# A hybrid decoder trunk: order of the first transfers, result in four parts, RWKV preparation without GpSimd

## What was changed

The first transfers are vec, three weight units, the input in four parts, mf, the fourth weight unit, mseq and mg, each with semaphores of its own; TensorE waits for mf; ScalarE splits three weight units, starts on the input as its parts come in, and splits the fourth unit after the sixth tile. The result leaves in four parts, each after its two tiles. In the preparation GpSimd's four products of a tile go to VectorE, the factor 1 + (a-1) k_a is computed by ScalarE as k_a a + (1 - k_a), and the exponential shifted by one token is computed by ScalarE into RA, so that VectorE has one product for it instead of one of 543 columns and two of 8.

```diff
--- before.py
+++ after.py
@@ -188,6 +188,7 @@
         warm = place("warm", [P, 8], F32, [small_at - 32])
         shin = place("shin", [P, NM, NB], F32, [small_at])
         sh_h, sh_l = (place(n, [P, NM, NB], F32R, [w]) for n, w in (("sh_h", small_at + NM * NB * 4), ("sh_l", at[0])))
+        omk = place("omk", [P, NM], F32, [at[0]])
         assert at[0] + NM * NB * 4 <= end
         ps = es.enter_context(nc.psum_tensor("ps", [P, 8, 512], F32))
 
@@ -202,7 +203,8 @@
             return es.enter_context(nc.semaphore(name))
 
 
-        const_in = sem("const_in")
+        vec_in, mf_in, mg_in, eps_set, mg_done = sem("vec_in"), sem("mf_in"), sem("mg_in"), sem("eps_set"), sem("mg_done")
+        h_in = [sem(f"h_in{i}") for i in range(4)]
         raw_in = [sem(f"raw_in{i}") for i in range(4)]
 
         w_hi, w_lo = sem("w_hi"), sem("w_lo")
@@ -258,7 +260,7 @@
             elif part is not None:
                 body(4 * part, False)
             else:
-                groups(sp, name, body, peel_first=(base == 0), begun=begun)
+                groups(sp, name, body, begun=begun)
 
         def split_hi(act, name, u, j):
 
@@ -443,12 +445,16 @@
             for m in range(NM):
                 if q:
                     act.wait_ge(h_upd, 8 * (q // 2 - 1) + m + 1)
+                elif m % 2 == 0:
+                    act.wait_ge(h_in[m // 2], 16)
                 if sett is not None:
                     act.activation(xh[:, 2 * m:2 * m + 2, :], h[:, 2 * m:2 * m + 2, :], ACT.Copy,
                                    scale=v(V_NORM + q * NM + m)).then_inc(x_hi, 1)
                 if 8 * q + m - 1 > 0:
                     act.wait_ge(sq_added, 8 * q + m - 1)
                 act.activation(tb[m % 2][:, :, :], h[:, 2 * m:2 * m + 2, :], ACT.Square).then_inc(sq_ready, 1)
+                if q == 0 and m == 5:
+                    early_hi(act, "ffn0_in", 3)
             norm_act(act, q)
             if sett is None:
                 norm_copy_act(act, q)
@@ -2005,8 +2011,12 @@
                 for par, (dst, bias) in enumerate(((RA, V_W0), (RB, V_A0))):
                     act.wait_ge(R["sg_mm"], past(R["sg_mm"], 2 * m + par + 1))
                     act.activation(wh(dst, m), pair(2 * (m % 2) + par), ACT.Sigmoid, bias=v(bias + m)).then_inc(R["sg_cp"], 1)
+            act.wait_ge(R["kq_rs"], past(R["kq_rs"], 1))
             for m in range(NM):
                 u0, u2, u3, u6 = (t[:, :, :] for t in tmp[m % 2])
+                if m - 1 > 0:
+                    act.wait_ge(R["bo_mm"], past(R["bo_mm"], m - 1))
+                act.activation(u6, wh(RB, m), ACT.Identity, bias=omk[:, m:m + 1], scale=v(V_KA + m)).then_inc(R["ka"], 1)
                 act.wait_ge(R["scan"], past(R["scan"], m + 1))
                 if m - 1 > 0:
                     act.wait_ge(R["k_up"], past(R["k_up"], m - 1))
@@ -2015,6 +2025,12 @@
                     act.wait_ge(R["r_up"], past(R["r_up"], m - 1))
                 act.activation(u0, u2, ACT.Exp, scale=-DECAY).then_inc(R["ex"], 1)
                 act.activation(u3, u2, ACT.Exp, scale=DECAY).then_inc(R["ex"], 1)
+                ra = whole(RA)[:, m, :]
+                act.activation(ra[:, 1:T], flat(tmp[m % 2][1])[:, 0:T - 1], ACT.Exp, scale=-DECAY).then_inc(R["d0"], 1)
+                act.wait_ge(R["d0"], past(R["d0"], 2 * m + 1))
+                for lo, hi, n in ((0, TP, 64), (TP, T, TS)):
+                    first = act.activation(ra[:, lo:hi].rearrange("p (c t) -> p c t", t=n)[:, :, 0], M["ones"][:, 0:8], ACT.Copy)
+                first.then_inc(R["d0"], 1)
                 act.wait_ge(R["ex"], past(R["ex"], 2 * m + 1))
                 ec = flat(tmp[m % 2][0])
                 act.activation(ECE[:, m, 0:8], ec[:, 0:TP].rearrange("p (c t) -> p c t", t=64)[:, :, 63], ACT.Copy)
@@ -2029,6 +2045,7 @@
                 dve.wait_ge(R["a_up"], past(R["a_up"], m + 1))
                 dve.tensor_tensor(wh(BO, m), wh(v_, m), pair(2 + m % 2), ALU.mult).then_inc(R["bo_up"], 1)
             dve.wait_ge(R["kq_rt"], past(R["kq_rt"], 1))
+            dve.tensor_scalar(omk[:, :], vec[:, V_KA:V_KA + NM], -1.0, 1.0, ALU.mult, ALU.add)
             dve.reciprocal(tb[2][0:16, :, :], tb[2][0:16, :, :]).then_inc(R["kq_rs"], 1)
             for m in range(NM):
                 dve.wait_ge(R["kq_bc"], past(R["kq_bc"], m + 1))
@@ -2047,38 +2064,24 @@
                                            ALU.mult, ALU.add).then_inc(R["scan"], 1)
                 if m:
                     bonus(m - 1)
-                if m - 1 > 0:
-                    dve.wait_ge(R["bo_mm"], past(R["bo_mm"], m - 1))
-                dve.tensor_scalar(u6, wh(RB, m), -1.0, v(V_KA + m), ALU.add, ALU.mult).then_inc(R["ka"], 1)
                 dve.wait_ge(R["ka"], past(R["ka"], m + 1))
-                dve.scalar_tensor_tensor(wh(k_, m), u6, 1.0, wh(k_, m), ALU.add, ALU.mult).then_inc(R["kp"], 1)
+                dve.tensor_tensor(wh(k_, m), u6, wh(k_, m), ALU.mult).then_inc(R["kp"], 1)
+                dve.tensor_tensor(wh(RB, m), wh(BO, m), wh(RB, m), ALU.mult).then_inc(R["b1"], 1)
                 dve.wait_ge(R["kp"], past(R["kp"], m + 1))
                 dve.scalar_tensor_tensor(u6, wh(r_, m), v(V_RK + m), wh(k_, m), ALU.mult, ALU.mult).then_inc(R["rkk"], 1)
-                dve.wait_ge(R["ex"], past(R["ex"], 2 * m + 1))
-                dve.wait_ge(R["scan"], past(R["scan"], m + 1))
-                ra, kk = whole(RA)[:, m, :], whole(BO)[:, m, :]
-                dve.scalar_tensor_tensor(ra[:, 1:T], kk[:, 1:T], -1.0, flat(t0)[:, 0:T - 1], ALU.mult, ALU.mult).then_inc(R["d0"], 1)
-                dve.wait_ge(R["d0"], past(R["d0"], m + 1))
-                for lo, hi, n in ((0, TP, 64), (TP, T, TS)):
-                    first = dve.tensor_scalar(ra[:, lo:hi].rearrange("p (c t) -> p c t", t=n)[:, :, 0],
-                                              kk[:, lo:hi].rearrange("p (c t) -> p c t", t=n)[:, :, 0], -1.0, None, ALU.mult)
-                first.then_inc(R["a_up"], 1)
+                dve.wait_ge(R["d0"], past(R["d0"], 2 * m + 2))
+                dve.scalar_tensor_tensor(wh(RA, m), wh(BO, m), -1.0, wh(RA, m), ALU.mult, ALU.mult).then_inc(R["a_up"], 1)
+                dve.wait_ge(R["ex"], past(R["ex"], 2 * m + 2))
+                dve.wait_ge(R["b1"], past(R["b1"], m + 1))
+                dve.tensor_tensor(wh(RB, m), wh(RB, m), u3, ALU.mult).then_inc(R["b2"], 1)
+                dve.wait_ge(R["rkk"], past(R["rkk"], m + 1))
+                dve.tensor_tensor(wh(k_, m), wh(k_, m), u3, ALU.mult).then_inc(R["k_up"], 1)
+                dve.tensor_tensor(wh(r_, m), wh(r_, m), u0, ALU.mult).then_inc(R["r_up"], 1)
             bonus(NM - 1)
 
         def prep_pool(pool):
             pool.wait_ge(x_lo, 8 * SETS["wo"])
             make_halves(pool)
-            for m in range(NM):
-                u0, u2, u3, u6 = (t[:, :, :] for t in tmp[m % 2])
-                pool.wait_ge(R["ka"], past(R["ka"], m + 1))
-                pool.tensor_tensor(wh(RB, m), wh(BO, m), wh(RB, m), ALU.mult).then_inc(R["b1"], 1)
-                pool.wait_ge(R["ex"], past(R["ex"], 2 * m + 2))
-                pool.wait_ge(R["b1"], past(R["b1"], m + 1))
-                pool.tensor_tensor(wh(RB, m), wh(RB, m), u3, ALU.mult).then_inc(R["b2"], 1)
-                pool.wait_ge(R["rkk"], past(R["rkk"], m + 1))
-                pool.tensor_tensor(wh(k_, m), wh(k_, m), u3, ALU.mult).then_inc(R["k_up"], 1)
-                pool.tensor_tensor(wh(r_, m), wh(r_, m), u0, ALU.mult).then_inc(R["r_up"], 1)
-
 
         def rt(t, c, g, nt):
             return whole(t)[:, 4 * g:4 * g + 4, TP:T]
@@ -2722,15 +2725,22 @@
 
         block = es.enter_context(nc.Block())
 
-        def consts(e):
-            e.wait_ge(const_in, 16 * 7)
+        def h_part(t, i):
+
+            return t[:, 4 * i:4 * i + 4, :]
 
         @block.sync
         def _(sp):
-            for t, n in ((vec, "vec"), (mf, "mf"), (mseq, "mseq"), (mg_f, "mg")):
-                sp.dma_start(t[:], a[n]).then_inc(const_in, 16)
-            sp.dma_start(h[:, :, :], a["xT"]).then_inc(const_in, 16)
-            load_units(sp, "ffn0_in")
+            sp.dma_start(vec[:], a["vec"]).then_inc(vec_in, 16)
+            for j in range(3):
+                sp.dma_start(raw[j][:, 0:NM * P], a["w8"][j]).then_inc(raw_in[j], 16)
+            for i in range(4):
+                sp.dma_start(h_part(h, i), h_part(a["xT"], i)).then_inc(h_in[i], 16)
+            sp.dma_start(mf[:], a["mf"]).then_inc(mf_in, 16)
+            sp.dma_start(raw[3][:, 0:NM * P], a["w8"][3]).then_inc(raw_in[3], 16)
+            sp.dma_start(mseq[:], a["mseq"]).then_inc(mg_in, 16)
+            sp.dma_start(mg_f[:], a["mg"]).then_inc(mg_in, 16)
+            load_units(sp, "ffn0_in", begun=True)
             load_units(sp, "ffn0_out")
             gdn_sp(sp)
             load_units(sp, "ffn1_in")
@@ -2740,20 +2750,25 @@
             rwkv_sp(sp)
             load_units(sp, "ffn3_in")
             load_units(sp, "ffn3_out")
-            sp.wait_ge(h_upd, 8 * 6)
```

(28 more changed lines are left out.)

## The computation

```python
def rwkv_mixer(x, shift_prev, s0, ...):
    ...
    logw = -softplus(-(w0 + tanh(xw @ w1) @ w2)) - 0.5
    a = sigmoid(a0 + (xa @ a1) @ a2)
    kk = l2_normalize(heads(k * k_k))
    k = k * (1.0 + (a - 1.0) * k_a)
    y, s = rwkv7_recurrence(heads(r), exp(-exp(heads(logw))), heads(k), heads(v), -kk, kk * heads(a), s0)
    ...
    bonus = sum(heads(r) * heads(k) * r_k, axis=-1, keepdims=True) * heads(v)
    ...

def trunk(h, ...):
    for i in range(DEPTH):
        h = h + 0.5 * rms_norm(swiglu(rms_norm(h, ng[0]), ...), ng[1])
        u = rms_norm(h, ng[2])
        out = gdn_mixer(u, ...) if i % 2 == 0 else rwkv_mixer(u, ...)
        h = h + rms_norm(out, ng[3])
        h = h + 0.5 * rms_norm(swiglu(rms_norm(h, ng[4]), ...), ng[5])
    return h, ...
```

## The kernel as it stood

| | |
|---|---|
| median of 3 runs | 2990.75 us (2989.24 to 2994.31) |
| profiled execution | 2988.54 us, span 2986.5 us |
| TensorE matmul busy | 2697.8 us (90%) |
| VectorE, ScalarE, GpSimd busy | 1173.6, 857.1, 1073.7 us |
| share of the chain that ended last | TensorE 78%, VectorE 6%, GpSimd 2%, ScalarE 1%, DMA 1% |
| first matmul | 21.82 us |
| RWKV preparation, first scan to recurrence | 2127.16 to 2197.74 us |
| last update of h ends | 2979.46 us |

### Its profile

How to read it: one execution, slowest core, us unless ns; L and a number is a source line. 1 busy time by engine, 2 the same in 40 slices (tenths; PEclk the granted TensorE clock), 3 DMA queues, 4 the chain that set the end, 5 groups by cost and what they waited for, 6 DMA issues and landing times.

```text
span 2986.5 us, 60627 instructions
## 1 busy us (share of the span) xinstructions
PE 2697.8 (90%) x26449; PEld 2562.6 (86%) x26449; DVE 1173.6 (39%) x1405; ACT 857.1 (29%) x1163; POOL 1073.7 (36%) x507
## 2 busy tenths in 40 slices
PE   7999999997977899999999998888568888999997
PEld 6999989976864899999899998778357867899996
DVE  3333137826535333321433322611664555433312
ACT  3222232232312332222422222333323323422221
POOL 3444333424411334443344433133363412244432
PEclk9999999998987999999999999899779999999998
DMA  3223222210012222222122222021000011222321
GB/s 133 84 91 98 88 80 64 84 62 1 2 37 84 85 71 86 90 98 82 61 87 89 95 89 91 30 64 53 33 2 4 4 69 50 71 84 86 102 89 42
DMA packets 52716, 202.71 MB, mean 68 GB/s; under 512 B 6224, under 2 KB 6352, under 8 KB 52304
## 3 DMA queue, kind: packets, MB, share of 16 engines
q1 hardware_dynamic: 52560, 200.35, 20.4%
HBM read 190.65 MB, written 9.67 MB: 67 GB/s over the span
## 4 chain that ended last, share of the span: by engine, by line
PE 78%; issue 11%; DVE 6%; POOL 2%; ACT 1%; DMA 1%; SPq 0%; POOLq 0%; DVEq 0%; ACTq 0%
PE ps L332 21%; PE ps L330 20%; PE ps L331 20%; POOL wlo L300 1%; PE ps L348 1%; PE ps L350 1%; PE ps L349 1%; PE ps L2194 1%; PE ps L2186 1%; PE ps L627 1%; PE ps L386 1%; PE ps L2137 1%; PE ps L2142 1%; PE ps L632 1%; DVE sFM L2364 1%
## 5 line engine op out<-in xcount | busy, mean ns | idle before, releaser
L300 POOL TENSOR_TENSOR wlo<-raw,whi 128x1024 fp32r<-128x1024 f32 (+1 forms) x293 | 780.0, 2663 | 1430.4 <-ACT whi L275 1430.4
L330 PE MATMUL ps<-xh,whi 128*128 128x272 f32 x3664 | 1063.5, 290 | 28.6 <-POOL wlo L300 27.9
L332 PE MATMUL ps<-xh,wlo 128*128 128x272 f32 x3664 | 1066.5, 291 | 0.0
L331 PE MATMUL ps<-xl,whi 128*128 128x272 f32 x3664 | 1059.2, 289 | 0.0
L330 PEld LDWEIGHTS ps<-xh,whi 128*128 128x128 f32 x3664 | 695.4, 190 | 35.4 <-POOL wlo L300 20.1
L331 PEld LDWEIGHTS ps<-xl,whi 128*128 128x128 f32 x3664 | 696.6, 190 | 0.0
L332 PEld LDWEIGHTS ps<-xh,wlo 128*128 128x128 f32 x3664 | 694.5, 190 | 0.0
L275 ACT ACTIVATE whi<-raw 128x1024 fp32r<-128x1024 f32 (+1 forms) x293 | 330.8, 1130 | 1217.4 <-PE ps L332 1185.7
L332 PE MATMUL ps<-mh,wlo 128*128 128x272 f32 x1408 | 406.4, 289 | 0.0
L331 PE MATMUL ps<-ml,whi 128*128 128x272 f32 x1408 | 405.7, 288 | 0.0
L330 PE MATMUL ps<-mh,whi 128*128 128x272 f32 x1408 | 405.3, 288 | 0.0
(11 more groups left out here) (448 smaller groups left out, 3224.9 us busy)
## 6 DMA issues: line engine op xcount, KB each, us to landing
raw<-w SPq DMA_DIRECT2D x253, 512.0 KB, 3.5
raw<-w SPq DMA_DIRECT2D x64, 704.0 KB, 4.1
h<-xT SPq DMA_DIRECT2D x1, 2176.0 KB, 11.4
yT<-h SPq DMA_DIRECT2D x1, 2176.0 KB, 6.6
Sst<-state_gdn SPq DMA_DIRECT2D x4, 512.0 KB, 3.5
SG<-state_gdn SPq DMA_DIRECT2D x4, 512.0 KB, 3.5
gdn_s_s<-gG SPq DMA_DIRECT2D x4, 512.0 KB, 2.6
gdn_s_s<-gT SPq DMA_DIRECT2D x4, 512.0 KB, 2.6
```

The source lines that it names most:

```text
L300: pool.tensor_tensor(wlo[two][:, 0:kt * P], raw[slot][:, 0:kt * P], whi[two][:, 0:kt * P].bitcast(F32), ALU.subtract).then_inc(w_lo, 1)
L330: pe.matmul(o, wh, hi[:, r, :], start=(start and k == 0), stop=False)
L331: pe.matmul(o, wh, lo[:, r, :], start=False, stop=False)
L332: mm = pe.matmul(o, wl, hi[:, r, :], start=False, stop=(stop and k == kt - 1))
```

## On the chip

Run time went down by 1.0%.

| | before | after |
|---|---|---|
| median | 2989.24 us of 5 runs (2978.93 to 2994.31) | 2955.77 us of 5 runs (2951.84 to 2961.64) |
| ratio of the times | | 0.9896, 95% interval 0.9874 to 0.9919 |
| span of the profiled execution | 2986.5 us | 2957.5 us |

The account below looks back on a forecast made before the run. Most of the span was taken to be TensorE's unchanged matmuls, with the preparation bound by VectorE. Savings of 18 (preparation) + 5.6 (head) + 3.5 (exit) = 27 us gave 2964 us, range 2956 to 2974 us.

Parts of the forecast that it names:

- all three terms: Whole kernel, stretches where TensorE waits: RWKV preparation 18 us, head 5.6 us and exit 3.5 us saved, in sum 27 us.
- The preparation saves 18 us: RWKV preparation: eight tiles at some 6.4 us take 51 us instead of 70 us, less one microsecond for waits.
- the microsecond set aside for waits: RWKV preparation: one microsecond allowed for waits, though ScalarE was expected to run ahead; 18 us saved after it.
- Slow rows are GpSimd's doing and not the form of the operation: RWKV preparation: much of VectorE's 8.95 us tile is slowing by GpSimd; a product takes 0.73 us where GpSimd is idle.
- the rival: RWKV preparation: VectorE's products slow by form, tile 16.4 us, kernel about 3041 us; slower by over 0.2% given 0.02.
- ScalarE has 3 us for a tile and runs ahead: RWKV preparation: ScalarE has about 3 us of work for a tile and runs ahead; one microsecond allowed for waits.
- The head saves 5.6 us, as the first matmul waits for the masks until about 16 us: Kernel start: masks arrive behind three weight tiles and the input, about 4.4 MB, at 16 us; first matmul was at 21.82 us.
- The fourth weight split fits in ScalarE's gaps: Head: the fourth weight split, moved behind the first matmul's needs, fits in ScalarE's gaps; no size of its own given.
- The exit saves 3.5 us, with 3.1 us for the last quarter in place of 6.6 us from issue to landing: Kernel end: only the last quarter follows the last update, some 3.1 us, where 2176 KB took 6.6 us; 3.5 us saved.

## Afterwards

### Why the prediction was right

The prediction gave 2964 us with a range of 2956 to 2974 us; the time is 2955.77 us against 2989.24 us of before. It had the mechanism and the place of all three terms, and each was somewhat small: 27 us as forecast, 30.15 us in the profiled executions (head, RWKV preparation and exit), 33.5 us by the medians. The measured median lies just outside the range, 0.2 us under its lower end. Of the 8 us between the forecast and this median 1.5 us are the starting point: the forecast subtracts from 2990.75 us, the median of three runs of the kernel before, and with two more runs that median is 2989.24 us.

**The main cause of the gain is that GpSimd no longer reads SBUF beside VectorE in the RWKV preparation.** The stretch from the first scan to the recurrence shrank from 70.58 to 50.80 us, that is 19.78 of these 30.15 us. In the changed kernel 32 multiplications on GpSimd that nothing uses brought it to 76.68 us; 32 memsets in their place left it at 50.80 us. In the kernel before, GpSimd's four products of a tile moved to VectorE, with nothing else changed, brought it to 57.31 us. That is 13.27 us of the stretch's gain; with ScalarE's part (the k_a factor and the shifted exponential) already in place it was 10.84 us, from 61.64 to 50.80 us. The rest of the stretch's gain is ScalarE's part.

The account of a tile: with the four products moved to VectorE a tile took 7.13 us. Less 4 x 0.635 us for them, VectorE's own work in the kernel before is 4.59 us. The tile took 8.95 us there. So GpSimd's products cost VectorE 4.36 us a tile, 1.09 us each, where VectorE does one in 0.635 us (the distance between the starts of its rows). The offload was dearer to the engine it relieved than the work. GpSimd is also the slower engine for such a product: the Trainium skill, "GPSIMD Engine Reference", section "Elementwise — side-by-side cycle accounting", times an fp32 addition of two inputs of 2048 elements at 1.96 times VectorE's time. Here a product took 0.72 us on VectorE and 1.33 us on GpSimd at the end of the preparation of the kernel before, where VectorE runs a single operation beside it, with an operand in PSUM:

```profile
2196.31 1.33 POOL L2080 TENSOR_TENSOR rr<-rr,pt 128x544 f32<-128x544 f32 x1
```

The rule behind it is in the Trainium skill, "SBUF — State Buffer", section "Who interferes with whom": a VectorE instruction with two SBUF inputs contends with a GpSimd instruction that reads SBUF, and not with one that only writes. The runs agree on both halves: 1.61 us beside multiplications, 0.72 us beside memsets. The same section says that VectorE instructions with at most one SBUF input do not contend, outside VectorE's 2-port modes. The trace agrees for the product with an operand in PSUM, which kept 0.69 us. The two tiny operations of 8 columns with one SBUF input, however, took 1.26 us beside GpSimd and 0.25 us without it; whether they were in such a mode no run here shows.

Step by step:

- *The preparation saves 18 us.* It saved 19.78 us. The tile was forecast at 6.4 us and measured 6.33 us. From the first scan to the end of the last product the forecast was 51 us, and it came out at 50.65 us. The term was too small by the microsecond set aside for waits (there were none in the loop) and by the last step, which it left out: in the kernel before the recurrence waited for GpSimd's last product, 0.34 us behind VectorE's. For the tile it took 1.2 us for the scan and about 0.65 us for a product, less than the 1.29 and 0.73 us of the rows it named, and gave no reason. The distances between the starts of rows bear it out, 1.20 and 0.63 us.
- *Slow rows are GpSimd's doing and not the form of the operation.* This was inferred from a product of 0.73 us "where GpSimd is idle", against slow products. The product was misread: it starts at 2147.99 us, and GpSimd's own product starts at 2148.03 us, 0.04 us behind it, so GpSimd was not idle. The row is short although GpSimd ran beside it; VectorE had begun first, and it was GpSimd's row that came out long, 1.87 and not 1.33 us. That the value was right for a VectorE alone was in part luck. With GpSimd's products moved away the same operation takes 0.72 us, so the conclusion held: the rival, by which a tile would have taken 16.4 us and the kernel 3041 us, would show products of 1.7 us in tiles without GpSimd, and none there is over 0.78 us.
- *ScalarE has 3 us for a tile and runs ahead.* It has about 3.5 us, and never held VectorE up. But it does not run far ahead, as its exponentials wait for the tile's scan: in one tile of the changed kernel the shifted exponential is finished at 2140.99 us and VectorE reads it from 2141.36 us on. Its part is worth 57.31 - 50.80 = 6.51 us when the products are on VectorE already, and 8.94 us when they are not.
- *The head saves 5.6 us, as the first matmul waits for the masks until about 16 us.* It waited for them until 15.38 us in the profiled execution (6.44 us saved) and until 14.24 us with head and exit changed alone. The estimate laid 4.4 MB end to end at the rate of the transfers before, and was late by 0.6 us and more. Of the 1.14 us between the two arrivals, 0.9 us lie in when SyncE issued mf: at 4.84 and at 5.74 us.
- *The fourth weight split fits in ScalarE's gaps.* It did: TensorE was busy for all of the 25.50 us after the first matmul.
- *The exit saves 3.5 us, with 3.1 us for the last quarter in place of 6.6 us from issue to landing.* It saved 3.93 us, from 7.04 to 3.11 us from the last update to the end. The quarter was mis-sized: it landed in 2.7 us, and the 3.1 us had no row behind them.

GpSimd's timeline of the kernel before, beside the product that was misread:

```profile
2148.03 1.87 POOL L2074 TENSOR_TENSOR RB<-BO,RB 128x544 f32<-128x544 f32 x1 [2.25 <-DVE pt L2052]
2150.04 1.63 POOL L2077 TENSOR_TENSOR RB<-RB,pt 128x544 f32<-128x544 f32 x1
```

With only the preparation changed the kernel took 21.6 us less than before, with only head and exit changed 10.4 us less. Together that is 32.0 us, so no part of the gain was given back that these medians could show. What remains between 30.15 us and 33.5 us by the medians is inside the interval (24 to 38 us). A part of the scatter has a place: in the DeltaNet stage, which the change leaves alone. A window over it reads (stretch, its length, busy us and instructions of TensorE's matmuls, its loads, VectorE, ScalarE, GpSimd, then the granted clock, the DMA share, GB/s), in the trace of after,

```profile
451.00:1022.00 571.00, 501.99 (x4456) 445.35 (x4454) 305.65 (x474) 157.29 (x235) 181.47 (x101) 0.90 0.15 52
```

and in the trace of the kernel with ScalarE's part alone

```profile
457.00:1022.00 565.00, 496.94 (x4458) 440.85 (x4457) 303.94 (x474) 157.64 (x237) 181.75 (x101) 0.91 0.16 53
```

The same matmuls, within the few that a trace misses, were busy for 5 us more at a granted clock of 0.90 instead of 0.91. From reciprocal to reciprocal on VectorE this stage took 568.0 us in the profiled execution of before, 571.6 us in that of after, and 565.1 to 572.9 us in the others. Why the clock differs between executions stays open; a single execution can be several microseconds off for it.

### What to carry to other kernels

Where VectorE sets the pace, first look which of its rows with two SBUF operands lie beside GpSimd instructions that read SBUF, and compare them with the same form elsewhere in the trace. If they are about twice as long or more, GpSimd's help is paid for by VectorE, and the work may be cheaper on VectorE itself, as here, or on ScalarE where a scale, a bias or a function expresses it. Where VectorE does not set the pace, such rows need not cost anything. The changed kernel still has them in the FFNs, beside GpSimd's weight splits:

```profile
46.12 0.72 DVE L606 TENSOR_TENSOR ml<-tb,mh 128x544 f32 x1 [0.86 <-ACT mh L537]
50.27 1.97 DVE L606 TENSOR_TENSOR ml<-tb,mh 128x544 f32 x1 [0.86 <-ACT mh L537]
```

```profile
49.19 2.47 POOL L302 TENSOR_TENSOR wlo<-raw,whi 128x1024 fp32r<-128x1024 f32 x1 [4.70 <-ACT whi L277]
```

The 88 rows of this line take 1.86 us in the mean, yet TensorE is busy in all of the 340 us from 60 to 400 us.

At the start of a kernel, issue the transfers in the order in which the work up to the first matmul needs them, and give each its own semaphore, so that nothing waits for all of them. At the end, let a result leave in parts while its last tiles are still computed.

### What the runs showed of the hardware

- Taking turns costs less than the whole length of GpSimd's row. Beside four GpSimd multiplications of 128x544, VectorE's products began every 1.53 us, of which 0.64 us is their own; so by this estimate a multiplication held VectorE for about 0.9 us. A GpSimd product of the same size has a row of 1.33 us where hardly anything runs beside it. Against one such product of 1.33 us in the kernel before, VectorE's scan came out 1.14 us longer (2.42 and not 1.28 us). By the Trainium skill, "SBUF — State Buffer", section "Who interferes with whom", the two engines' shared port pair is an exclusive lock. The trace agrees in that they alternate, but what a multiplication held VectorE up for was shorter than its row.
- Which engine was held up went with which began first. In the kernel before, the product of VectorE that began 0.04 us ahead of GpSimd's kept 0.73 us, and GpSimd's took 1.87 us and not 1.33. Where a multiplication of GpSimd had begun 0.46 us ahead, VectorE's product took 1.22 us.
- Tiny operations pay as well: two of 8 columns took 1.26 us together beside GpSimd's products, and 0.25 us without them.
- A memset on GpSimd cost VectorE nothing: with four of 128x544 in 2.38 us beside each tile, the stretch stayed at 50.80 us.
- With the same order of transfers, the first matmul, behind mf, started at 14.24, 14.68, 14.96 and 15.38 us in four kernels' profiled executions. Both parts vary: mf was issued at 4.75 to 5.74 us and landed 9.4 to 10.2 us later.
